# A setup stage: modulation rows kept by column quadrants, one store on another queue, and the next stage's first loads moved forward

### What is the reference?

```python
ada = jax.nn.silu(c) @ w_ada + b_ada            # (9, 1024) @ (1024, 6144)
sh1, sc1, gt1, sh2, sc2, gt2 = jnp.split(ada[:, None, :], 6, axis=-1)
h = modulate(x, g_norm1, sh1, sc1)              # rms_norm(x, g) * (1 + scale) + shift
proj = h @ w_in                                 # (1024, 1536)
u = gelu(proj[..., :512]); v = gelu(proj[..., 512:1024]); s_in = proj[..., 1024:]
v = head_layer_norm(v, ln_g, ln_b)
a_out = u * chunk_spatial_mix(v, w_s, b_s)      # causal 128 x 128 gating
b_out = s5_mixer(s_in, ...)                     # complex diagonal state space, 32 groups x 64 states
x = x + gt1 * (concat(a_out, b_out) @ w_out)
h = modulate(x, g_norm2, sh2, sc2)
x = x + gt2 * hier_moe(h, ...)                  # 32 experts, top 2
```

### What does the change do?

The modulation is laid out by quadrants. Each 512-column chunk is multiplied as four column tiles of 128, and tile j's nine rows stand at partitions 32j to 32j+8, so that a chunk's result is 128 partitions x 128 elements and not 9 x 512; the conditioning vectors are padded with zeros to 32. `rows` and `g12` are kept in the same layout. Two chunks are multiplied ahead of the state tables' transposes as before, five (before six) between those and the `wx` transposes, two (before none) ahead of the Toeplitz products, and the last three (before four) behind them.

ScalarE's queue, not SyncE's, stores the Toeplitz rows, the later modulation rows and the two halves of the rotations. SyncE's queue stores the modulation's first four chunks as soon as they are ready, and then loads, still within `setup`, the first 256 prompt rows, the first gain and shift, four weight pieces and the layer-norm vectors. Their tiles are allocated ahead of `setup`. `b_in` is loaded ahead of the first two chunks.

```diff
+            with ExitStack() as front:
+                first_rows(S, front)
+                setup(nc, S, a)
+                mixin(nc, S, a, o)
...
+def load_win(sp, S, a, n):
+    k = slice(n % WIN_RAW * KD // WIN_RAW, (n % WIN_RAW + 1) * KD // WIN_RAW)
+    c = (1, 0, 2)[n // WIN_RAW]
+    sp.dma_start(S.win_raw[:, n % WIN_RAW, :, :],
+                 a.w_in[0].rearrange("(k p) n -> p k n", p=P)[:, k, c * DA:(c + 1) * DA]).then_inc(S.win_in[n % WIN_RAW], 16)
...
+        MT = 32
+        CT = P // MT
-        rows = sb(st, "rows", [9, 6 * D])
-        cT = sb(st, "cT", [P, KD, 9])
+        rows = sb(st, "rows", [P, NW, P])
+        cT = sb(st, "cT", [P, KD, MT])
-        ada = sb(st, "ada_part", [9, WB, 512])
-        g12 = sb(st, "g12", [9, 2, D])
+        ada = sb(st, "ada_part", [P, WB, P])
+        g12 = sb(st, "g12", [P, 2, 2, P])
...
+        def quad(j, r=9):
+            return slice(j * MT, j * MT + r)
...
                 for n in range(WB, NW):
                     sp.wait_ge(ada_mm, n - WB + 1)
                     load_ada(n)
+                    if n == 9:
+                        sp.wait_ge(rows_ok, 8)
+                        for j in range(CT):
+                            sp.dma_start(by_quad(S.ada_d)[:, 0:4, j, :], rows[quad(j), 0:4, :]).then_inc(rows_out, 16)
...
-                sp.wait_ge(k_ok, 1)
-                sp.dma_start(S.kpad_d[:, :, P:2 * P], k0).then_inc(k_out, 16)
-                sp.wait_ge(rot_ok, 1)
-                sp.dma_start(S.rot_d[:, :, :, 0:NCH // 2], rot[:, :, :, 0:NCH // 2]).then_inc(rot_out, 16)
-                sp.wait_ge(rows_ok, NW + 8)
-                sp.dma_start(S.ada_d, rows[:, :]).then_inc(rows_out, 16)
-                sp.wait_ge(rot_ok, 2)
-                sp.dma_start(S.rot_d[:, :, :, NCH // 2:NCH], rot[:, :, :, NCH // 2:NCH]).then_inc(rot_out, 16)
+                sp.wait_ge(rows_out, 16 * CT)
+                sp.dma_start(S.x[:, 0, :], a.x_prompt[0][0:P, :]).then_inc(S.x_in[0], 16)
+                sp.dma_start(S.gain[:, :], S.ada_d[0:1, D:2 * D].to_broadcast([P, D])).then_inc(S.mod_in, 16)
+                sp.dma_start(S.shift[:, :], S.ada_d[0:1, 0:D].to_broadcast([P, D])).then_inc(S.mod_in, 16)
+                for n in range(WIN_RAW):
+                    load_win(sp, S, a, n)
...
                 for n in range(NW):
-                    part = rows[:, n * 512:(n + 1) * 512]
+                    part = rows[:, n, :]
                     pool.wait_ge(ada_free, WB + n + 1)
                     rk.link(pool.tensor_tensor(part, part, ada[:, n % WB, :], ALU.add))
...
+                evac_ada(9, NW)
+                act.wait_ge(k_ok, 1)
+                act.dma_start(S.kpad_d[:, :, P:2 * P], k0).then_inc(k_out, 16)
+                act.wait_ge(rows_ok, NW + 8)
+                for j in range(CT):
+                    act.dma_start(by_quad(S.ada_d)[:, 4:NW, j, :], rows[quad(j), 4:NW, :]).then_inc(rows_out2, 16)
+                act.wait_ge(rot_ok, 1)
+                act.dma_start(S.rot_d[:, :, :, 0:NCH // 2], rot[:, :, :, 0:NCH // 2]).then_inc(rot_out, 16)
+                act.wait_ge(rot_ok, 2)
+                act.dma_start(S.rot_d[:, :, :, NCH // 2:NCH], rot[:, :, :, NCH // 2:NCH]).then_inc(rot_out, 16)
...
-                    for k in range(KD):
-                        last = pe.matmul(pa[0:9, b, :], cT[:, k, :], wada[:, b, k, :], start=k == 0, stop=k == KD - 1)
-                    last.then_inc(ada_mm, 1)
+                        for k in range(KD):
+                            for j in range(CT):
+                                last = pe.matmul(pa[quad(j, MT), b, 0:P], cT[:, k, :], wada[:, b, k, j * P:(j + 1) * P],
+                                                 start=k == 0, stop=k == KD - 1)
+                        last.then_inc(ada_mm, 1)
...
-                ada_chunks(1, 4)
+                ada_chunks(2, 7)
...
+                ada_chunks(7, 9)
                 pe.wait_ge(dve_s, 5)
...
-                ada_chunks(4, NW // WB)
+                ada_chunks(9, NW)
```

More of the change, by code:

```diff
@@ L188, in build @@
             tables(S, early)
-            setup(nc, S, a)
-            mixin(nc, S, a, o)
+            with ExitStack() as front:
+                first_rows(S, front)
+                setup(nc, S, a)
+                mixin(nc, S, a, o)
             spent, names = names, ExitStack()
@@ L239, in tables, with first_rows @@
     S.bs_samp = sb(stack, "bs_samp", [NS, HEADS])
+WIN_RAW = 4
+def first_rows(S, stack):
+    sb, sem = S.sb, S.sem
+    S.win_raw = sb(stack, "win_raw", [P, WIN_RAW, KD // WIN_RAW, DA])
+    S.x = sb(stack, "x", [P, 2, D])
+    S.gain = sb(stack, "gain1", [P, D])
+    S.shift = sb(stack, "shift1", [P, D])
+    S.lng = sb(stack, "lng", [P, DA])
+    S.lnb = sb(stack, "lnb", [P, DA])
+    S.ln_in, S.mod_in = sem("ln_loaded"), sem("mod1_loaded")
+    S.win_in, S.x_in = [sem(f"win_loaded{i}") for i in range(WIN_RAW)], [sem("x_loaded0"), sem("x_loaded1")]
+def load_win(sp, S, a, n):
[3 more added lines that the diff above has]
+                 a.w_in[0].rearrange("(k p) n -> p k n", p=P)[:, k, c * DA:(c + 1) * DA]).then_inc(S.win_in[n % WIN_RAW], 16)
 def setup(nc, S, a):
@@ L272, in setup @@
         dtmp = sb(st, "dtmp", [GC, G, GC])
-        ada_used = sem("ada_part_used")
+        ada_used, z_rows, z_c, rows_out2 = sem("ada_part_used"), sem("z_rows"), sem("z_c"), sem("ada_rows_stored2")
         powers_ok, pool_m = sem("powers_ready"), sem("pool_m")
@@ L284, in setup, with by_quad @@
         pa = S.psum(st, "ps_ada", [P, WB, 512])
+        def quad(j, r=9):
+            return slice(j * MT, j * MT + r)
+        def by_quad(t):
+            return t.rearrange("m (n j c) -> m n j c", j=CT, c=P)
         ident = S.ident
@@ L305, in _ @@
                 sp.dma_start(dt[:, :], a.log_dt[0:1, :].rearrange("o (a g) -> (o a) g", g=2)).then_inc(lam_in, 16)
+                for i, t in enumerate((a.ssm_b_re, a.ssm_b_im)):
+                    sp.dma_start(b_in[:, i, :, :], t[0].rearrange("(a g) p h -> (g p) a h", g=2)).then_inc(small, 16)
                 for n in range(WB):
                     load_ada(n)
-                for i, t in enumerate((a.ssm_b_re, a.ssm_b_im)):
-                    sp.dma_start(b_in[:, i, :, :], t[0].rearrange("(a g) p h -> (g p) a h", g=2)).then_inc(small, 16)
+                sp.wait_ge(z_rows, 2)
+                for j in range(CT):
+                    sp.dma_start(rows[quad(j), :, :], by_quad(a.b_ada)[:, :, j, :].to_broadcast([9, NW, P])).then_inc(bada_s, 16)
                 sp.dma_start(dd[:, :], a.ssm_d[0].rearrange("g h -> h g")).then_inc(small, 16)
@@ L315, in _ @@
                                  a.b_s[0].rearrange("h t -> t h")[0:DSEQ, :]).then_inc(small, 16)
-                sp.dma_start(rows[:, :], a.b_ada.to_broadcast([9, 6 * D])).then_inc(bada_s, 16)
-                sp.dma_start(g12[:, 0, :], a.g_norm1.to_broadcast([9, D])).then_inc(bada_s, 16)
-                sp.dma_start(g12[:, 1, :], a.g_norm2.to_broadcast([9, D])).then_inc(bada_s, 16)
+                for i, t in enumerate((a.g_norm1, a.g_norm2)):
+                    for j in range(CT):
+                        sp.dma_start(g12[quad(j), i, :, :], by_quad(t)[:, :, j, :].to_broadcast([9, 2, P])).then_inc(bada_s, 16)
                 for n in range(WB, NW):
@@ L330, in _ @@
                 sp.dma_start(S.kpad_d[:, :, 0:P], zero[:, :].unsqueeze(1).to_broadcast([GC, G, P])).then_inc(k_out, 16)
-                sp.wait_ge(k_ok, 1)
-                sp.dma_start(S.kpad_d[:, :, P:2 * P], k0).then_inc(k_out, 16)
-                sp.wait_ge(rot_ok, 1)
-                sp.dma_start(S.rot_d[:, :, :, 0:NCH // 2], rot[:, :, :, 0:NCH // 2]).then_inc(rot_out, 16)
-                sp.wait_ge(rows_ok, NW + 8)
-                sp.dma_start(S.ada_d, rows[:, :]).then_inc(rows_out, 16)
-                sp.wait_ge(rot_ok, 2)
-                sp.dma_start(S.rot_d[:, :, :, NCH // 2:NCH], rot[:, :, :, NCH // 2:NCH]).then_inc(rot_out, 16)
+                sp.wait_ge(rows_out, 16 * CT)
[4 more added lines that the diff above has]
+                    load_win(sp, S, a, n)
+                sp.dma_start(S.x[:, 1, :], a.x_prompt[0][P:2 * P, :]).then_inc(S.x_in[1], 16)
+                sp.dma_start(S.lng[:, :], a.ln_g.rearrange("o h d -> o (h d)").to_broadcast([P, DA])).then_inc(S.ln_in, 16)
+                sp.dma_start(S.lnb[:, :], a.ln_b.rearrange("o h d -> o (h d)").to_broadcast([P, DA])).then_inc(S.ln_in, 16)
                 sp.wait_ge(ws_blk, 16 * NSEQ)
@@ L341, in _ @@
                 sp.wait_ge(rot_out, 32)
-                sp.wait_ge(rows_out, 16)
+                sp.wait_ge(rows_out2, 16 * CT)
             @block.gpsimd
             def _(pool):
+                pool.memset(rows[:, :, :], 0.0).then_inc(z_rows, 1)
+                pool.memset(g12[:, :, :, :], 0.0).then_inc(z_rows, 1)
                 ids = Steps(pool, id_steps)
@@ L371, in imag_step @@
                         im.did(pool.tensor_scalar(m_im, m_im, -1.0, None, ALU.mult))
-                pool.wait_ge(bada_s, 48)
```

(53 more changed lines are left out.)

### What did one profiled run look like?

The page is one execution under the profiler, slowest core; times in us unless marked ns, Lnnn a source line. Parts: engine busy times, 40 slices in busy tenths (PEclk is TensorE's granted clock), DMA queues, the critical chain, the costliest instruction groups (busy, mean ns, idle before and its releaser), DMA issues. The chain is left out here.

```text
span 1631.1 us, 25164 instructions
## 1 busy us (share of the span) xinstructions
PE 1313.1 (81%) x6323; PEld 1006.4 (62%) x6324; DVE 1005.7 (62%) x2064; ACT 572.6 (35%) x1002; POOL 659.5 (40%) x511
## 2 busy tenths in 40 slices
PE   6991899999976773999999772899999999998000
PEld 1240688888844442788888651787888887886000
DVE  6994755665525983355555454685554685673598
ACT  1022422322212124122211111685544685673232
POOL 2941232233212870334444332374434375454450
PEclk9996999999996986999999885899999999999555
DMA  8758311111228128354455561899776799993994
GB/s 234 258 164 271 99 59 71 51 51 58 65 74 142 49 75 306 127 184 156 162 186 171 172 203 55 285 366 380 268 270 222 247 383 348 324 367 132 353 359 170
DMA packets 177866, 322.73 MB, mean 198 GB/s; under 512 B 21781, under 2 KB 106069, under 8 KB 177536
## 3 DMA queue, kind: packets, MB, share of 16 engines
q1 hardware_dynamic: 162618, 276.19, 50.3%
q0 software_dynamic: 13664, 45.70, 7.7%
q10 hardware_dynamic: 1536, 0.26, 0.1%
HBM read 235.73 MB, written 86.39 MB: 197 GB/s over the span
## 5 line engine op out<-in xcount | busy, mean ns | idle before, releaser
L2098 POOL TENSOR_TENSOR down_lo<-expert_raw,down_hi (+1 forms) x64 | 154.1, 2430 | 182.2 <-ACT down_hi L2188 182.2
L2234 DVE TENSOR_TENSOR up_lo<-expert_raw,up_hi (+1 forms) x128 | 165.1, 1349 | 19.8 <-ACT up_hi L2183 19.7
L636 PE MATMUL ps_up<-up_hi,xT_hi 128*128 x400 | 162.9, 407 | 2.9 <-DVE up_lo L2234 2.9
L638 PE MATMUL ps_up<-up_hi,xT_lo 128*128 x400 | 158.7, 397 | 0.0
L637 PE MATMUL ps_up<-up_lo,xT_hi 128*128 x400 | 158.5, 396 | 0.0
L2183 ACT ACTIVATE up_hi<-expert_raw (+1 forms) x128 | 125.7, 1061 | 2.1 <-DMA expert_raw<-in_w 1.0
L636 PE MATMUL ps_out<-wout_hi,catT_hi 128*128 128x512 f32 (+1 forms) x272 | 111.1, 409 | 1.7 <-DVE catT_lo L1678 1.6
L637 PE MATMUL ps_out<-wout_lo,catT_hi 128*128 128x512 f32 (+1 forms) x272 | 109.2, 402 | 0.0
L638 PE MATMUL ps_out<-wout_hi,catT_lo 128*128 128x512 f32 (+1 forms) x272 | 109.1, 401 | 0.0
L799 POOL TENSOR_TENSOR v<-v,lng 128x512 f32<-128x512 f32 (+1 forms) x17 | 21.9, 1286 | 192.8 <-DVE v L948 192.8
L2228 DVE TENSOR_TENSOR xT_lo<-ps_xT,xT_hi 128x512 fp32r<-128x512 f32 x102 | 65.7, 686 | 51.5 <-ACT xT_hi L2176 51.4
(11 more groups left out here) (382 smaller groups left out, 3285.1 us busy)
## 6 DMA issues: line engine op xcount, KB each, us to landing
expert_raw<-in_w SPq DMA_DIRECT2D x96, 1024.0 KB, 9.5
expert_rows<-yo SPq DMA_DIRECT2D x49, 512.0 KB, 7.7
wada<-in_w_ada SPq DMA_DIRECT2D x12, 2048.0 KB, 8.1
x<-in_x_prompt SPq DMA_DIRECT2D x32, 512.0 KB, 4.0
expert_rows<-blank SPq DMA_DIRECT2D x31, 512.0 KB, 4.1
x_rows<-x SPq DMA_DIRECT2D x16, 512.0 KB, 2.7
moe_in_rows<-h SPq DMA_DIRECT2D x16, 512.0 KB, 3.0
x<-x_rows SPq DMA_DIRECT2D x16, 512.0 KB, 9.4
```

The source lines that it names most:

```text
L636: pe.matmul(out, left(0, k), right(0, k), start=k == 0, stop=False)
L638: last = pe.matmul(out, left(1, k), right(0, k), start=False, stop=k == n - 1)
L2098: pool.tensor_tensor(down_piece(down_lo, run, m), raw_piece(run, 2, m, 1), down_piece(down_hi, run, m).bitcast(F32), ALU.subtract).then_in ...
L2234: dve.tensor_tensor(up_piece(up_lo, run, m), raw_piece(run, m // 2, m % 2, KD // 2), up_piece(up_hi, run, m).bitcast(F32), ALU.subtract).t ...
```

### How fast was the old version?

| | before |
|---|---|
| median of 3 executions | 1633.88 us |
| the profiled execution: its time, its span | 1633.12 us, 1631.1 us |
| mean granted TensorE clock | 0.899 |
| TensorE busy in the span | 1313.1 us (81%) |
| VectorE busy | 1005.7 us (62%) |
| GpSimd busy | 659.5 us (40%) |
| ScalarE busy | 572.6 us (35%) |
| 64 to 100 us: TensorE, VectorE, GpSimd busy | 33.73, 33.97, 18.82 us |
| 100 to 127 us: the same | 24.88, 26.41, 15.31 us |
| 127 to 150 us: the same | 0.00, 1.73, 2.84 us |

### What was predicted before the run?

VectorE was taken to bound `setup`, then the last rotation store and the next block's wait. 21 us from the earlier end plus 7 us from the shorter wait made 28 us: 1606 us expected, range 1594 to 1622.

### Did it help?

Change in run time: -1.1%.

| | before | after |
|---|---|---|
| median | 1633.49 us (4 executions) | 1615.36 us (1613.51 to 1617.57, 4 executions) |
| ratio, 95% interval | | 0.9891, 0.9868 to 0.9915 |
| the profiled execution: time, span | 1633.12, 1631.1 us | 1617.57, 1615.9 us |
| mean granted TensorE clock | 0.899 | 0.885 |
| VectorE's last product of `setup` ends | 128.72 us | 118.94 us |

The kernel is 18.1 us faster by the medians; 27.9 were forecast (1606 against the 1633.88 us known then). The profiled executions differ by 15.6 us; the one after is the slowest of its four. In their traces the stretch up to the first projection gained 16.6 us: 9.4 because `setup` ends sooner and 7.1 because the next block waits less.

What follows compares the result with a forecast made beforehand.

Steps and rivals of the forecast that it cites:

- an earlier end of `setup`: End of `setup`: VectorE done at 107 to 111 us, next block starting near 121 instead of 142, 21 us.
- VectorE is relieved by smaller GpSimd steps: GpSimd's modulation in `setup`: a quarter of the elements, 21 operations well under 1 us each, so VectorE stalls less.
- the last two doublings of the table: VectorE's rotation table in `setup`: 5 us of stalls were to go in its last two doublings.
- few more before: VectorE in `setup`: a few us more of stalls lost, besides the chains' 12 and the last doublings' 5.
- 12 us of stalls leaving VectorE's chains of tiny products: VectorE's tiny products in `setup`: 12 us of port stalls gone; four took 6.81 us beside GpSimd, 0.80 alone.
- the last store takes 11 us as before, so `setup` ends at 121: Second rotation store closing `setup`: still about 11 us, so the next block starts near 121 instead of 142.
- 7 us from the early loads: Start of the next block: rows, modulation and weights already landed, so most of the 8.4 us wait goes, 7 us.
- TensorE leaves the path if the column tiles overlap: TensorE's 7 us modulation chunks in `setup`: with any overlap of the four column tiles, transfers pace them.
- a danger: Toeplitz products in `setup`: no overlap, 10 us chunks, last doublings held some 15 us, 1640 us; slower had chance 0.03.

### Why was the prediction right in direction and too large?

**What made the kernel faster: the quadrants.** With the early loads put back into the next block, the kernel took 1617.73 us; with the quadrants put back too, 1640.95 us. So the quadrants are worth 23.2 us in this order of work. The rest of the change (the new order, the stores on ScalarE's queue, no early loads) costs 7.5 us without them (1640.95 against 1633.49 us before): in the trace VectorE ends `setup` 5.5 us later than before the change, and the block closes another 2.8 us later behind that. The early loads bring 2.4 us (1617.73 to 1615.36). Each term is the difference of two kernels, and together they make the measured 18.1 us.

**What fell short.** Of the 28 us forecast, 21 were to come from an earlier end of `setup` and 7 from the next block's shorter wait. The traces show 9.4 and 7.1: VectorE's last product came 9.8 us sooner and not about 20, and the store behind it took longer and not the same time. The measured 1615.36 us lies in the range of 1594 to 1622 because the range was wide enough for both misses, not because the two steps held.

**Right: VectorE is relieved by smaller GpSimd steps.** The prediction put 5 us on the last two doublings of the table; they run from 101.11 to 128.72 us before and from 96.61 to 118.94 after, 5.3 us less. Its "few more before" came too: the products ahead of the chains took 3.4 us less (36.9 to 33.5). At the two sizes measured, VectorE's loss to a step goes with the step's elements: 1.06 us beside 512 elements, 0.25 us beside 128. The prediction's words that the steps themselves (20 in the trace, not 21) fall to well under 1 us hold only beside small work (0.45 to 0.75 us); beside large products a 128-element step still takes 2.3 to 2.65 us. The Trainium skill ("SBUF — State Buffer", section "SBUF: two separate sides") says that VectorE and GpSimd hold their common port pair as an exclusive lock for a whole instruction; the trace agrees in both directions: GpSimd's 128-element step beside a large product lasts about as long as that product (2.3 to 2.65 us against 2.29), and a VectorE product beside one grows, from 2.29 to 2.54 us.

**Wrong: 12 us of stalls leaving VectorE's chains of tiny products.** The step that failed is to read the 6.81 us of four tiny products (from 65.34 us, before the change) as the modulation's doing. Beside them GpSimd ran one modulation step of 1.25 us and then a large table step of 5.04 us, which the change leaves alone:

```profile
65.64 1.25 POOL L384 TENSOR_TENSOR rows<-rows,g 9x512 f32<-9x512 f32 x1
66.86 5.04 POOL L369 TENSOR_TENSOR m_im<-m_im,big 128x2304 f32<-128x2304 f32 x1
```

The prediction expected those large steps early enough to fall beside large products; held up by the small steps before them, they came only 2.8 to 5.2 us sooner, and two still fell on the chains (5.79 and 6.08 us). From the first tiny product to the start of the table the gain was 2.7 us (16.85 to 14.13). With the large steps done by VectorE itself those products took 0.80 us and VectorE ended 8.6 us sooner. VectorE also began its products 3.2 us later (29.10 against 25.86 us), waiting for the last of the small loads, which landed later than before; the prediction had not counted that. With the quadrants undone it still began at 29.22 us, so they are not the cause; no run isolates which other part of the change is. So it ended at 118.9 us, 9.8 us sooner, and not at 107 to 111.

**Wrong: the last store takes 11 us as before, so `setup` ends at 121.** It ended at 132.8, 11.8 us later than forecast; some 9.9 of these are VectorE's later end (118.9 against some 109), the rest is the store. That store, the second half of the rotations, landed 13.1 us after its issue, the first half took 16.6, and the transfer engines were full from 104 to 132 us. With the early loads left to the next block, or all but gain and shift issued some 35 us sooner, each half landed in 9.0 us and the block ended at 127.9 and 127.8 us. The early loads were priced only by the wait that they end, and not by what they take from the stores.

**Right in the term, wrong in the sum: 7 us from the early loads.** The wait at the next block's start fell from 8.4 to 1.3 us as forecast. But 4.9 us of that were paid back at the end of `setup`, and putting the loads back cost only 2.4 us (1617.73 against 1615.36), with overlapping intervals. Issued sooner, into gaps between the chunks, they kept the short wait without that price: 1612.2 us.

**Right: TensorE leaves the path if the column tiles overlap.** A chunk fell from 7.0 to 1.85 us at the full clock and 3.64 us at the low one. The prediction had named a danger: tiles that do not overlap, chunks of 10 us, and Toeplitz products one chunk later that hold VectorE up, 1640 us in all. The tiles overlapped. With the quadrants undone, at 7 us a chunk, those products held VectorE up by only 1.03 us; that run's 1640.95 us came from VectorE's stalls and the late first store.

**Not separated:** of the 23.2 us of the quadrants, VectorE's end accounts for 15.9 in the trace: 14.4 of these are the same VectorE instructions taking longer beside GpSimd, and 1.0 is its wait for TensorE's Toeplitz products. The rest goes with the last chunk, which TensorE finishes later and behind which ScalarE's queue holds the first rotation store. No run gave TensorE the quadrants and GpSimd the long steps.

### What carries over to other kernels?

Before a stall is credited to a change, look up what the other engine was doing in that very stretch: here the stall belonged to steps that the change left alone. A load moved ahead of a block's end has to find gaps in the transfers; beside the closing stores the early loads cost 4.9 us in the trace, and issuing 3.5 MB of them some 35 us sooner, where there were gaps, gave 5.0 us back in the trace and 3.2 by the medians. A store queued behind an unrelated late event can set the end even when its data have long been ready: with the early loads issued sooner and the large steps on VectorE, which was done at 110.2 us, the first half of the rotations, ready before 97 us, left at 111.34 and the block still closed at 128.2.

### What did the runs show of the hardware?

- Four 32-column tiles in float32 ran a chunk in 1.85 us (two chunks in 3.70 us) against 6.95 us for the same products on nine columns (13.90 us for two): 3.8 times. The Trainium skill ("TensorE: Matmul & The Clock Gate", section "Part 3: Packing small matmuls — row/col tiling") gives 2.38 times for three column tiles; the trace agrees that such tiles overlap, and its 3.8 times is for four.
- The shorter chunks left TensorE idle between transfers, and its granted clock fell with that: over 27 to 64 us it was busy for 18.27 us at a clock of 0.60 (30.27 us at 0.91 before), and over 100 to 132 us for 3.64 us at 0.50 (24.88 us of 100 to 127 at 1.00 before). A chunk at the low level (1.2 GHz) took 3.64 us. Six chunks waited for their transfer all the same (21.6 us in all from 27 to 105 us); whether the 1.8 us more of the last one held up the stores behind it, no run shows.
- Which engine's queue issued the 4 MB of stores did not matter: 1616.48 us from SyncE's, 1615.36 from ScalarE's. The Trainium skill ("DMA: Bandwidth & Descriptors", section "Issuing engines are not separate DMA queues") says that all of them run on the same 16 transfer engines; the trace agrees.
